# Where the softmax denominators are added up in a block-causal attention stage

## The edit

The ones matmul of each tile is gone. VectorE copies a block's first exponential tile into an fp32 accumulator `sacc` and adds every later tile to it (two accumulators, taken in turn); the exponential that reuses a `PT` buffer now waits for that sum too. One fp32 ones matmul per block, placed in TensorE's queue ahead of the next block's product with V of tile 3 (`kc == 3`), adds over the partitions; the closing steps move from tile 1 to tiles 4 (ScalarE) and 5 (VectorE), and from 3 to 7 on GpSimd. To make room, `rb` shares the buffer of `qf[0]`, with a wait for GpSimd's square of it, and `osq` becomes bf16.

```diff
@@ -1048,11 +1048,13 @@
         self.qn = [t("qn%d" % i, [128, 2, T], BF16) for i in range(2)]
         self.qr = [t("qr%d" % i, [128, T], BF16) for i in range(2)]
         self.PT = [t("PT%d" % i, [128, 512], BF16) for i in range(3)]
-        self.ra, self.rb = t("ra", [128, 512]), t("rb", [128, 512])
-        self.rsum, self.osq = t("rsum", [128, 512]), t("osq", [128, 512])
+        self.ra = t("ra", [128, 512])
+        self.sacc = [t("sacc%d" % i, [128, 512]) for i in range(2)]
+        self.rsum, self.osq = t("rsum", [128, 512]), t("osq", [128, 512], BF16)
         self.sqr, self.sqn = t("sqr", [128, 512], BF16), t("sqn", [128, 512], BF16)
         self.sqk = C.sqt
         self.qf = [t("qf%d" % i, [128, 512]) for i in range(2)]
+        self.rb = self.qf[0]
         self.acc = [t("oacc%d" % i, [128, 512]) for i in range(2)]
         self.kst, self.rsk = t("kst", [128, 2, 16]), [t("rsk%d" % i, [128, 32]) for i in range(2)]
         self.wa, self.wb = t("wa", [128, 1024], BF16), t("wb", [128, 2048], BF16)
@@ -1067,7 +1069,7 @@
         self.qmm, self.qv, self.qss, self.qrs, self.qsq = C.q_mm.use(8 * 4), C.q_v.use(8 * 10), C.q_ss.use(16), C.q_rs.use(32), C.q_sq.use(24)
 
         self.smm, self.ex, self.ov = (x.use(28 * 8) for x in (C.s_mm, C.s_ex, C.s_ov))
-        self.mk = C.s_mk.use(8 * 8)
+        self.mk, self.ds, self.sm = C.s_mk.use(8 * 8), C.s_ds.use(28 * 8), C.s_sm.use(16)
         self.oa, self.on, self.pq = C.o_a.use(32), C.o_n.use(16), C.o_q.use(2 + 28)
         self.fs, self.fa, self.fv = C.o_ss.use(2), C.glu_a.use(4), C.glu_v.use(16)
         self.tiles = []
@@ -1213,6 +1215,8 @@
                 dve.scalar_tensor_tensor(out=self.ra[:], in0=X[:, :], scalar=C.cols[:, C_GQR:C_GQR + 1], in1=R.c[:, sl],
                                          op0=ALU.mult, op1=ALU.mult).then_inc(v.sem, 1)
                 dve.wait_ge(self.qmm.sem, self.qmm.at(4 * q + 2))
+                dve.wait_ge(self.qsq.sem, self.qsq.at(3 * q + 1))
+                dve.wait_ge(v.sem, v.at(n0 + 1))
                 dve.scalar_tensor_tensor(out=self.rb[:], in0=Y[:, :], scalar=C.cols[:, C_GQS:C_GQS + 1], in1=R.s[:, sl],
                                          op0=ALU.mult, op1=ALU.mult).then_inc(v.sem, 1)
                 dve.wait_ge(v.sem, v.at(n0 + 3))
@@ -1288,7 +1292,8 @@
                 self.s_pe(pe, n + 2)
             if kc == 0:
                 pe.wait_ge(self.on.sem, self.on.at(b - 1))
-                pe.wait_ge(self.oa.sem, self.oa.at(2 * b - 1))
+            if kc == 3 and b > 0:
+                self.sum_pe(pe, b - 1)
             if jl >= 0:
                 pe.wait_ge(self.mk.sem, self.mk.at(4 * b + jl + 1))
             else:
@@ -1296,18 +1301,40 @@
             last = n + 1 == self.first[b + 1]
             pt = self.PT[n % 3]
             pe.matmul(C.ps[3 + b % 2][:, c0:512], lhsT=self.Vt[p % 2][:, kc, hl * 128:(hl + 1) * 128], rhs=pt[:, c0:512],
-                      start=kc == 0, stop=last)
-            pe.matmul(C.ps[5][:, c0:512], lhsT=C.onesb[:, :], rhs=pt[:, c0:512], start=kc == 0,
-                      stop=last).then_inc(self.ov.sem, 1)
+                      start=kc == 0, stop=last).then_inc(self.ov.sem, 1)
             if n % 2 and p < 3:
                 self.prep_pe(pe, p + 1, (n % 56) // 2)
+        self.sum_pe(pe, 15)
         for qb in range(2):
             pe.wait_ge(self.pq.sem, self.pq.at(30))
             pe.matmul(C.ps[qb][:, :], lhsT=C.onesf[:, :], rhs=self.acc[qb][:], start=True, stop=True).then_inc(self.fs.sem, 1)
 
+    def sum_pe(self, pe, b):
+
+        pe.wait_ge(self.ds.sem, self.ds.at(self.first[b + 1]))
+        pe.wait_ge(self.oa.sem, self.oa.at(2 * b - 1))
+        pe.matmul(self.C.ps[5][:, :], lhsT=self.C.onesf[:, :], rhs=self.sacc[b % 2][:], start=True,
+                  stop=True).then_inc(self.sm.sem, 1)
+
+    def sum_dve(self, dve, n):
+
+        h, qb, kc, jl = self.tiles[n]
+        b, c0 = 2 * h + qb, max(jl, 0) * 128
+        acc, pt = self.sacc[b % 2], self.PT[n % 3]
+        if jl >= 0:
+            dve.wait_ge(self.mk.sem, self.mk.at(4 * b + jl + 1))
+        else:
+            dve.wait_ge(self.ex.sem, self.ex.at(n + 1))
+        if kc == 0:
+            dve.wait_ge(self.sm.sem, self.sm.at(b - 1))
+            dve.tensor_copy(out=acc[:], in_=pt[:]).then_inc(self.ds.sem, 1)
+            return
+        dve.wait_ge(self.ds.sem, self.ds.at(n))
+        dve.tensor_tensor(out=acc[:, c0:512], in0=acc[:, c0:512], in1=pt[:, c0:512], op=ALU.add).then_inc(self.ds.sem, 1)
+
     def close_act(self, act, b):
 
-        act.wait_ge(self.ov.sem, self.ov.at(self.first[b + 1]))
+        act.wait_ge(self.sm.sem, self.sm.at(b + 1))
         act.wait_ge(self.on.sem, self.on.at(b))
         act.activation(out=self.rsum[:], in_=self.C.ps[5][:, :], func=AF.Ln).then_inc(self.oa.sem, 1)
         act.wait_ge(self.oa.sem, self.oa.at(2 * b + 1))
@@ -1325,10 +1352,11 @@
                 act.wait_ge(self.krs.sem, self.krs.at(2 * p + 2))
             act.wait_ge(self.smm.sem, self.smm.at(n + 1))
             act.wait_ge(self.ov.sem, self.ov.at(n - 2))
+            act.wait_ge(self.ds.sem, self.ds.at(n - 2))
             act.activation(out=self.PT[n % 3][:, c0:512], in_=C.ps[n % 3][:, c0:512], func=AF.Exp,
                            scale=self.rsk[p % 2][:, 16 * hl + kc:16 * hl + kc + 1],
                            bias=C.maskb[:, 0:1] if kc < 8 else C.zeroc[:, 0:1]).then_inc(self.ex.sem, 1)
-            if kc == 1 and b > 0:
+            if kc == 4 and b > 0:
                 self.close_act(act, b - 1)
             if n % 2 and p < 3:
                 self.prep_act(act, p + 1, (n % 56) // 2)
@@ -1357,7 +1385,8 @@
             if jl >= 0:
                 dve.wait_ge(self.ex.sem, self.ex.at(n + 1))
                 dve.memset(self.PT[n % 3][64:128, jl * 128:jl * 128 + 64], 0.0).then_inc(self.mk.sem, 1)
-            if kc == 1 and b > 0:
+            self.sum_dve(dve, n)
+            if kc == 5 and b > 0:
                 self.close_dve(dve, b - 1)
             if n % 2 and p < 3:
                 self.prep_dve(dve, p + 1, (n % 56) // 2)
@@ -1390,7 +1419,7 @@
             self.prep_pool(pool, 0, s)
         for n, (h, qb, kc, jl) in enumerate(self.tiles):
             b, p = 2 * h + qb, h // 2
-            if kc == 3 and b > 0:
+            if kc == 7 and b > 0:
                 self.close_pool(pool, b - 1)
             if n % 2 and p < 3:
                 self.prep_pool(pool, p + 1, (n % 56) // 2)
@@ -1492,7 +1521,7 @@
     C.tb_d = nc.dram_tensor("tb_scr", [128, 8, 2, 4, 129], F32, kind="Internal").ap()
 
     for name in ("const_ld", "prep_v", "prep_a", "sq", "ssq", "rs", "xn", "tr", "xcp", "gate_mm", "up_mm", "down_mm",
-                 "silu", "hmul", "xacc", "pos_ld", "rope_v", "rope_a", "z_mm", "z_cp", "kr_mm", "sqk", "kr_v", "kp_mm", "k_ev", "k_tn", "k_sm", "o_q", "p_v", "p_vst", "p_yst", "p_kst", "p_tst",
+                 "silu", "hmul", "xacc", "pos_ld", "rope_v", "rope_a", "z_mm", "z_cp", "kr_mm", "sqk", "kr_v", "kp_mm", "k_ev", "k_tn", "k_sm", "o_q", "s_ds", "s_sm", "p_v", "p_vst", "p_yst", "p_kst", "p_tst",
                  "p_a16", "p_tr", "p_ev", "p_km", "p_z", "p_ta", "ssm_v", "ssm_a", "bu_mm", "y_mm", "glu_a", "glu_v", "ssqA_v", "k_mm", "k_ss", "k_sq", "k_rs",
                  "k_n", "v_mm", "v_cp", "q_mm", "q_ss", "q_sq", "q_rs", "q_v", "s_mm", "s_ex", "s_mk", "s_ov", "o_a",
                  "o_n", "o_ss", "out_st", "stage"):
```

## The program it belongs to

```python
s = einsum('bhqd,bhkd->bhqk', q, k) * scale
s = where(k_chunk <= q_chunk, s, -inf)
p = softmax(s, axis=-1)
o = einsum('bhqk,bhkd->bhqd', p, v)
```

## Baseline

| | |
|---|---|
| median of 3 runs | 4296.35 us (4292.58 to 4299.17) |
| profiled execution: its own time | 4299.39 us |
| its span, slowest core | 4297.9 us |
| span of the 8 cores | 4269.1 to 4297.9 us |
| PE, DVE, ACT, POOL busy, whole span | 88%, 50%, 17%, 5% |
| 224 tiles of the attention, in the slowest core's trace | about 2799 to 3112 us |
| PE, DVE, ACT, POOL busy from 3033 to 3072 us | 35.35, 9.49, 27.14, 10.25 us of 39 |

### Profiler output for the unedited kernel

How to read it: one execution, slowest core, us unless ns; L and a number is a source line. 1 busy time by engine, 2 the same in 40 slices (tenths; PEclk the granted TensorE clock), 3 DMA queues, 4 the chain that set the end, 5 groups by cost and what they waited for, 6 DMA issues and landing times.

```text
span 4297.9 us, 50785 instructions; the slowest of 8 cores (4269.1 to 4297.9 us)
## 1 busy us (share of the span) xinstructions
PE 3772.6 (88%) x17716; PEld 1503.2 (35%) x17716; DVE 2128.5 (50%) x3864; ACT 726.1 (17%) x1017; POOL 216.1 (5%) x322
## 2 busy tenths in 40 slices
PE   3999999999672999999999675488887999999997
PEld 0333333333131444444443233133233444444442
DVE  3566666666525344455555226433223445555555
ACT  2000000000331000000000524255602000000002
POOL 0000000000000000000000000122200000000000
PEclk9999999999785999999999787699988999999997
DMA  6355455454137244343432233100034334343432
GB/s 144 54 96 91 79 88 94 79 88 75 25 84 171 49 70 78 66 82 63 85 59 40 54 96 87 20 13 8 1 69 88 59 67 81 63 84 60 88 59 88
DMA packets 60146, 306.13 MB, mean 71 GB/s; under 512 B 5888, under 2 KB 6272, under 8 KB 31744
## 3 DMA queue, kind: packets, MB, share of 16 engines
q0 software_dynamic: 33408, 235.94, 31.9%
q1 hardware_dynamic: 26496, 66.94, 4.8%
HBM read 515.69 MB, written 23.10 MB: 125 GB/s over the span
## 4 chain that ended last, share of the span: by engine, by line
PE 79%; DVE 8%; issue 4%; DMA 3%; ACT 3%; SPq 1%; DVEq 1%; another core or an unknown queue 0%; POOL 0%; ACTq 0%; POOLq 0%
PE psv L535 43%; PE ps L512 12%; PE ps L514 9%; PE psv L701 3%; DVE sb_xT L562 2%; PE psv L1425 2%; PE psv L1275 1%; ACT sb_sqt L112 1%; PE ps L100 1%; PE ps L701 1%; DMA sb_xT<-x_own 1%; DMA sb_xT<-x_pre 1%; PE ps L1300 1%; PE psv L1273 1%; PE ps L1298 1%
## 5 line engine op out<-in xcount | busy, mean ns | idle before, releaser
L535 PE MATMUL psv<-sb_xnT,sb_ws 128*128 128x512 bf16 x8448 | 1870.8, 380 | 38.1 <-DVE sb_xnT L126 38.1
L562 DVE SCALAR_TENSOR_TENSOR sb_xT<-ps,sb_xT 128x512 f32<-128x512 f32 x2112 | 1284.8, 682 | 0.1
L535 PEld LDWEIGHTS psv<-sb_xnT,sb_ws 128*128 128x128 bf16 x8448 | 825.0, 98 | 1033.4 <-issue 52.5
L582 DVE TENSOR_TENSOR sb_H<-sb_sg,psv 128x512 bf16<-128x512 f32 x264 | 181.7, 688 | 1306.5 <-PE psv L535 1306.5
L512 PE MATMUL ps<-sb_H,sb_ws 128*128 128x512 bf16 x2112 | 797.4, 378 | 28.0 <-DVE sb_xT L562 23.3
L514 PE MATMUL ps<-sb_H,sb_ws 128*128 128x512 bf16 x2112 | 798.4, 378 | 0.0
L554 ACT ACTIVATE sb_sg<-psv 128x512 f32<-128x512 f32 x264 | 157.7, 597 | 2396.8 <-PE psv L535 2396.8
L512 PEld LDWEIGHTS ps<-sb_H,sb_ws 128*128 128x128 bf16 x2112 | 203.9, 97 | 658.9 <-issue 549.9
L100 PE MATMUL ps<-sb_sqt,sb_onesb 128*128 128x512 bf16 x208 | 113.3, 570 | 189.2 <-ACT sb_sqt L112 187.0
L514 PEld LDWEIGHTS ps<-sb_H,sb_ws 128*128 128x128 bf16 x2112 | 204.1, 97 | 109.0
L112 ACT ACTIVATE sb_sqt<-sb_xT 128x512 bf16<-128x512 f32 x192 | 112.1, 624 | 326.6 <-SPq L1603 210.6
(11 more groups left out here) (226 smaller groups left out, 1999.3 us busy)
## 6 DMA issues: line engine op xcount, KB each, us to landing
sb_ws<-w1g POOLq DMA_DIRECT2D x44, 1024.0 KB, 16.8
sb_ws<-w1u POOLq DMA_DIRECT2D x44, 1024.0 KB, 21.6
sb_ws<-w1d POOLq DMA_DIRECT2D x44, 1024.0 KB, 10.3
sb_ws<-w2g POOLq DMA_DIRECT2D x22, 1024.0 KB, 14.6
sb_ws<-w2u POOLq DMA_DIRECT2D x22, 1024.0 KB, 18.9
sb_ws<-w2d POOLq DMA_DIRECT2D x22, 1024.0 KB, 10.2
sb_ws<-win POOLq DMA_DIRECT2D x12, 1024.0 KB, 10.6
sb_tb<-tb_scr SPq DMA_DIRECT2D x16, 516.0 KB, 5.7
```

The lines of the kernel that those rows point to most:

```text
L535: ins = pe.matmul(bank[:, :], lhsT=w[:, dc, fc * 128:(fc + 1) * 128], rhs=self.xnT[:, dc, hb * 512:(hb + 1) * 512], start=dc == 0, stop=dc ...
L562: dve.scalar_tensor_tensor(out=x, in0=C.ps[4 + di % self.nd][:, :], scalar=0.5, in1=x, op0=ALU.mult, op1=ALU.add).then_inc(self.acc.sem, 1)
L582: dve.tensor_tensor(out=self.H[k % 2][:, fc, hb * 512:(hb + 1) * 512], in0=self.sg[gi % 2][:], in1=C.ps[2 + gi % 2][:, :], op=ALU.mult).th ...
```

## Forecast, written ahead of the run

TensorE was taken to set the attention loop's pace, the exponential to limit the last 56 tiles. Savings of 9 plus 12 us, less 1 for the last block's close, gave 20 us saved: 4276 us, range 4258 to 4304.

## Timing with the edit

Change in run time: +1.4%.

The changed kernel takes 4356.59 us in the median, the one before 4296.74 us beside it: 1.0138 times as long, 95% interval 1.012 to 1.0155, so 60 us slower where 20 us faster were forecast. Some executions, of every kernel, have one die disturbed and slowed; all times and profiles here are of undisturbed executions, or of the cores of an undisturbed die.

A forecast was written before the change was run, and what follows sets the result against it.

The forecast's parts named there:

- the sums on VectorE: 224 sums in the attention loop, 0.62 us each on average: about 138 us, plus perhaps 20 for collisions.
- close to full: VectorE nearly full while the next pair of heads is prepared: sums on top of some 92 us, in a 280 us stage.
- half of TensorE's gain: While the next heads are prepared, masks and evictions stand behind sums, so half the gain arrives, entered as 12 us.
- the last 56 tiles: With nothing to prepare, the exponential at about 0.84 us a tile becomes the limit, 9 us less than before.
- TensorE's saving of 43 us: One of four matmuls removed per tile, 0.21 us each, over 176 full and 48 narrower attention tiles: about 43 us.
- The 16 fp32 matmuls: Added ones matmuls on TensorE, estimated at full clock at 0.9 us each, 14 us together.
- 39 us: TensorE's side in all: matmuls removed, fp32 ones matmuls added, a new block's wait for the Ln (some 10 us) gone.
- the 280 us: Length of the stage against which VectorE's load of sums and existing work was held.
- The way to slower: Most sums at the contended 1.0 to 1.4 us, VectorE over 310 us paces the stage: about 4315 us; slower: chance 0.17.

## Looking back

### Why the prediction was wrong

The forecast was 4276 us, 20 us faster; measured were 4356.6 us, 60 us slower. There are two causes, in two parts of the attention loop, and for each a run that made one half of the change alone shows a loss of that size.

**Main cause: the sums on VectorE, dear beside GpSimd, pace the part of the loop in which the next heads are prepared: 41 us lost on the slowest core, 35 on average.** With all sums added and the ones matmuls kept, that part took 295.2 us against 253.6 (293 on average over the cores). With half of each add left out of the changed kernel it took 262 us on average, against 289. The prediction had sized the sums at 138 us plus 20 for collisions; the records of the changed kernel have 142.6 us for the 160 full adds alone and 172.7 us for all sums and copies together (142.6 + 10.0 + 8.3 + 5.1 + 6.7). So this term was 15 us too small, but the step that failed is what was made of it. The prediction said that VectorE would be close to full, and from that took only half of TensorE's gain away. VectorE was busy for 218 of 295 us of this part, 74%, and not full; but its queue is in order, and over the whole loop an exponential waited 48 us in all for sums (39.7 for adds, 8.7 for copies) and TensorE 33 us for masks that stood behind them, twice as long as before. The whole gain went, and 41 us more.

How dear the sums are depends on GpSimd. With GpSimd's products cut to a sixteenth the adds fell from 891 to 693 ns, that part to 256 us on average over four cores, against 289 for the changed kernel, and the kernel to 4309.6 us. Of these 33 us, 7 come without the change too. The other 26 are the price of VectorE's sums and GpSimd's products side by side; how they divide into longer adds and TensorE's wait for GpSimd's squares (13.7 us in the changed kernel, 0.6 with the cut, 2.3 before the change), to which the prediction gave nothing, was not shown. By the Trainium skill, SBUF — State Buffer, section "Who interferes with whom", a `tensor_tensor` with both inputs in SBUF contends with GpSimd's reads; the trace agrees, with 692 ns for an add alone and 1.44 us beside a GpSimd product.

**Second cause: TensorE's clock, in the last 56 tiles, where nothing is prepared: 20 us lost.** The prediction gave these tiles to the exponential, at 0.84 us a tile and 9 us less than before. That step failed outright. With the ones matmuls taken away and no sums put in, they took 80.6 us in place of 59.4, at a granted clock of 0.50 throughout, on seven of eight cores, with TensorE busy for 78.1 us of it; with the sums added and the matmuls kept, 61.1 us at 1.00. A tile of three matmuls cost 1.50 us at the half clock and four had cost 1.07 at the full one. The prediction read the clock of this stretch nowhere and carried it over from the kernel before. The sums have a part in it as well: in the changed kernel, whose clock is 0.72 here, halving each add brought these tiles from 79.2 to 64.6 us at 0.85. So the loss here needs the missing matmul, and its size depends on the sums too; how it divides between them is open. In the changed kernel the clock fell at the ends of blocks, where masks stood behind sums, and each time came back within 2 us of the end of an fp32 ones matmul; without sums there were no such matmuls and it stayed down on all cores but one. That these matmuls bring it back was not tested.

**TensorE's saving of 43 us, less even where the clock held.** Three quarters of it, 32 us, fall into the part with preparation. Without the matmuls and without sums that part was 13 to 21 us shorter, at 0.90 to 0.94. The last 56 tiles gave it all back, so this half of the change by itself came to 1.0024 times the kernel before.

**The 16 fp32 matmuls** were put at 14 us and have 26.5 us in the records, 1.7 us each; the estimate took the full clock, and they ran at both levels. That is a small term. So are two loose numbers of the sum: half of what 39 us leave for the part with preparation (29 us) is 14 to 15 us, where 12 were entered, and the 280 us against which VectorE's load was held are neither the 313 us of the loop before nor the 293 of the forecast.

**The way to slower** that the prediction named, contended adds that keep VectorE over 310 us, was the right engine and the right collision. But it came about with VectorE at 263 us in a loop of 374, and its time of 4315 us left the clock out. Giving TensorE one dead matmul per tile back made the changed kernel 24 us faster (4332.2 and 4332.7 us). In the loop it won 14 us on average, the last 56 tiles going from 79 to 71 us at a clock of 0.95; the rest lies ahead of the loop, where nothing was changed.

### What to carry to other kernels

Before you take work off TensorE, ask what clock it will be granted afterwards: a loop that runs at the full clock on four matmuls a tile may, on three, fall to the half one and stay there (80.6 us in place of 59.4 here). An elementwise operation with two SBUF inputs on VectorE must be priced with what GpSimd does at that time, and its cost to an in-order queue is read from who stands behind it, not from VectorE's share of busy time (74% here). Undo each half of such a change alone: what looked like one loss had different causes in different stretches. And read the stage on every core: part of a gain in kernel time can lie where nothing was changed.

### What the hardware showed that was not expected

- A loop can stay at the 1.2 GHz level while the profile has TensorE busy nearly all the time: 78.11 of 80.60 us at a granted clock of 0.50, on seven of eight cores, in the kernel without ones matmuls and without sums. The same loop with four matmuls per tile came back to 1.00 within two steps of 6 us after the same dip. It is not the number of three alone: with halved adds on VectorE the same three matmuls per tile ran at 1.00 for over 30 us. The Trainium skill, TensorE: Matmul & The Clock Gate, section "What's actually happening", has the throttled state as the default and activity as what releases it; the two levels agree with the trace, but here steps that the profile has as fully busy (6.00 of 6.00 us) stayed at 0.50, and the measurement decides. A busy record holds the pipeline's latency (0.61 us each there, 0.40 to 0.57 from one start to the next), so it is not a measure of the work. What in the mix of these matmuls decides is left open.
- VectorE and GpSimd slow each other: adds of 692 ns took up to 1.63 us, and GpSimd's squares of the keys 1226 ns on average against 1037. A product on VectorE of 64x512 beside them went from 683 to 864 ns on average.
- Dead work made a loop faster: with 224 extra matmuls the changed kernel's attention loop took 354 us on average over the cores, against 368.
